# Last stage of a decoder layer: the gate product of two token tiles as seven block products

## What was changed

The turned rows of two tiles, cut in halves of the contraction, are the four blocks m11, m12 (first tile) and m21, m22 (second tile) of a 2x2 block matrix, the weight is four blocks o11 to o22, and the 2x2 block product, eight block products before, is made from seven. VectorE makes the four weight sums (128 x 2048 elements each), GpSimd the four row sums of each pair (128 x 512), VectorE puts the seven products together (five sums of 128 x 512 a pair), ScalarE copies both halves of each turned tile and one product into SBUF. The order of work, the stores, the buffers and the PSUM banks follow from this; for the last pair products 7 and 4 are in two pieces of 256 columns. Outside the stage, four semaphores get names at the top, and the expert stage's item table is allocated in that stage alone.

```diff
+                x1, xn = ([view(arena_w, D * (8 + 2 * j + b), D) for b in (0, 1)] for j in (0, 1))
+                g11, g12, g21, g22 = (view(arena_w, D * 12 + BANK * j, BANK) for j in range(4))
+                x2 = [view(arena_w, D * (16 + b), D) for b in range(4)]
+                junk = view(arena_m, 0, D)
+                xnT = [view(arena_w, D * (14 + b), K, P) for b in (0, 1)] + [view(arena_m, D * (4 + b), K, P) for b in (0, 1)]
+                held = sb("c_held", [P, 3 * BANK + 32], ctx=ctx)
+                w1, w2, w4 = (view(a, D * at, KH, BANK) for a, at in ((arena_m, 1), (arena_m, 6), (arena_w, 20)))
+                r1, r2, r3, r4 = (view(a, at, KH, P) for a, at in ((arena_m, 3 * D), (arena_m, 3 * D + BANK), (held, 0), (held, BANK)))
+                u = held[:, 2 * BANK:3 * BANK]
+                small = held[:, 3 * BANK:3 * BANK + 32]
+                dst = [small[:, 4 * b:4 * b + TOP_K].bitcast(I32) for b in (0, 1)]
+                gts = [small[:, 8 + 4 * b:8 + 4 * b + TOP_K] for b in (0, 1)]
+                ms, rms, rstd = (small[:, 16 + j:17 + j] for j in range(3))
+                o11, o21, o12, o22 = (w_gate[:, k:k + KH, n:n + BANK] for n in (0, BANK) for k in (0, KH))
+                w3 = o12
                 TB = banks[2:4]
+                O = banks[4:8]
+                emb_banks = [banks[at:at + 2] for at in (0, 4, 6, 0, 4, 6, 0, 0)]
+                left, right = slice(0, BANK), slice(BANK, D)
+                halves = (left, right)
+                last = PAIRS - 1
+                ORDERS = [(1, 2, 7, 5, 6, 3, 4)] + [(1, 7, 5, 6, 2, 3, 4)] * (PAIRS - 1)
+
+                def rows(p):
+
+                    return [xnT[(2 * p + t) % 4][:, k:k + KH, :] for t in (0, 1) for k in (0, KH)]
+
+                def ready(p, product):
+
+                    return 7 * p + ORDERS[p].index(product) + 1
+
+                whole = [(slice(0, BANK), O[3])]
+                pieces = [(slice(0, BANK // 2), O[3]), (slice(BANK // 2, BANK), banks[0])]
...
@@ -2452,23 +2464,40 @@
                         def load(n):
                             if n >= 2:
                                 sp.wait_ge(sem("summed"), n - 1)
...
+                        load(3)
+                        for p in range(PAIRS):
+                            if p < last:
+                                load(2 * p + 4)
+                            if p:
+                                store(p - 1, 4, 1, 0, g21, "stored21")
+                            if p < last:
+                                load(2 * p + 5)
+                            store(p, 1, 1, 1, g22, "stored22")
+                            store(p, 2, 0, 0, g11, "stored11")
+                            store(p, 3, 0, 1, g12, "stored12")
+                        for j, (part, _) in enumerate(pieces):
+                            store(last, 4 + j, 1, 0, g21, "stored21", part)
+                        sp.wait_ge(sem("stored22"), 16 * PAIRS)
+                        sp.wait_ge(sem("stored11"), 16 * PAIRS)
+                        sp.wait_ge(sem("stored12"), 16 * PAIRS)
+                        sp.wait_ge(sem("stored21"), 16 * PAIRS + 16)
-                        for n in range(T):
...
+                        def row_sums(p):
+                            m11, m12, m21, m22 = rows(p)
+                            pool.wait_ge(sem("kept"), 4 * p + 4)
+                            for order, (to, a, b, how, product) in enumerate((
+                                    (r3, m11, m21, ALU.subtract, 7), (r1, m21, m22, ALU.add, 5),
+                                    (r2, r1, m11, ALU.subtract, 6), (r4, m12, r2, ALU.subtract, 3))):
+                                if order >= 2:
+                                    pool.wait_ge(sem("rows"), 4 * p + order)
+                                if p:
+                                    pool.wait_ge(sem("prod"), ready(p - 1, product))
+                                pool.tensor_tensor(to, a, b, how).then_inc(sem("rows"), 1)
+
+                        for n in range(4):
+                            gather(n)
+                        row_sums(0)
+                        for p in range(1, PAIRS):
+                            for n in (2 * p + 2, 2 * p + 3):
+                                if n < T:
+                                    gather(n)
+                            row_sums(p)
+
                     @block.vector
                     def _(dve):
                         def sum_rows(n):
                             b = n % 2
-                            if n >= 3:
-                                dve.wait_ge(sem("out"), 2 * (n - 2))
+                            if n >= 4:
+                                dve.wait_ge(sem("out"), 4 * (n // 2 - 2) + (4 if n % 2 else 3))
...
                         def scale(n):
                             dve.wait_ge(sem("rms"), n + 1)
                             dve.reciprocal(rstd, rms).then_inc(sem("rstd"), 1)
+                            if n >= 2:
+                                dve.wait_ge(sem("xnT_psum"), n - 1)
                             dve.wait_ge(sem("rstd"), n + 1)
-                            dve.scalar_tensor_tensor(xn[n % 2], x2[n % 3], rstd, gain_row[:, :], ALU.mult, ALU.mult).then_inc(sem("xn"), 1)
-
-                        def keep(n):
-                            dve.wait_ge(sem("xnT_psum"), n + 1)
-                            dve.tensor_copy(xnT_flat[n % 2][:, halves[1]], TB[1][:, :]).then_inc(sem("xnT_dve"), 1)
-
-                        def finish(n):
-                            b = n % 2
-                            if n == 0:
-                                dve.wait_ge(emb_kept, 2 * T)
-                            if n >= 2:
-                                dve.wait_ge(sem(f"stored{b}"), 32 * (n // 2))
-                            for j, part in enumerate(pieces(n)):
-                                dve.wait_ge(sem("sig"), 2 * n + j + 1)
-                                dve.tensor_tensor(outt[b][:, part], emb[:, n, part], sig[:, part], ALU.mult).then_inc(sem("gated"), 1)
-                                dve.wait_ge(sem("gated"), 2 * n + j + 1)
-                                dve.tensor_tensor(outt[b][:, part], outt[b][:, part], x2[n % 3][:, part], ALU.add).then_inc(sem("out"), 1)
-
+                            dve.scalar_tensor_tensor(xn[n % 2], x2[n % 4], rstd, gain_row[:, :], ALU.mult, ALU.mult).then_inc(sem("xn"), 1)
+
+                        def split(p):
+                            dve.wait_ge(sem("first"), p + 1)
+                            dve.wait_ge(sem("prod"), ready(p, 6))
+                            dve.tensor_tensor(u, O[1][:, :], u, ALU.add).then_inc(sem("sums"), 1)
+                            if p:
+                                dve.wait_ge(sem("stored22"), 16 * p)
+                            dve.wait_ge(sem("sums"), 5 * p + 1)
+                            dve.tensor_tensor(g22, O[2][:, :], u, ALU.add).then_inc(sem("sums"), 1)
+                            dve.wait_ge(sem("sums"), 5 * p + 2)
+                            for part, bank in pieces if p == last else whole:
+                                m = dve.tensor_tensor(g22[:, part], bank[:, part], g22[:, part], ALU.add)
+                            m.then_inc(sem("sums"), 1)
+
+                        def right_of_first(p):
+                            dve.wait_ge(sem("prod"), ready(p, 3))
+                            if p:
+                                dve.wait_ge(sem("stored12"), 16 * p)
+                            dve.tensor_tensor(g12, O[2][:, :], u, ALU.add).then_inc(sem("sums"), 1)
+
+                        def left_of_second(p):
+                            if p:
+                                dve.wait_ge(sem("stored21"), 16 * p)
+                            for j, (part, bank) in enumerate(pieces if p == last else whole):
+                                dve.wait_ge(sem("prod"), 7 * p + 7 + j)
+                                dve.tensor_tensor(g21[:, part], bank[:, part], u[:, part], ALU.add).then_inc(sem("sums"), 1)
+
+                        def finish(n, half, g, gates_made, cols=slice(0, BANK)):
+                            at = slice(half * BANK + cols.start, half * BANK + cols.stop)
+                            dve.wait_ge(sem("sig"), gates_made)
+                            dve.tensor_tensor(g[:, cols], emb[:, n, at], g[:, cols], ALU.mult).then_inc(sem("gated"), 1)
+                            dve.wait_ge(sem("gated"), gates_made)
+                            dve.tensor_tensor(g[:, cols], g[:, cols], x2[n % 4][:, at], ALU.add).then_inc(sem("out"), 1)
+
+                        dve.tensor_tensor(w1, o12, o11, ALU.subtract).then_inc(sem("w_sums"), 1)
+                        dve.wait_ge(sem("w_sums"), 1)
+                        dve.tensor_tensor(w3, o22, o12, ALU.subtract).then_inc(sem("w_sums"), 1)
                         sum_rows(0)
+                        dve.tensor_tensor(w2, o22, w1, ALU.subtract).then_inc(sem("w_sums"), 1)
                         scale(0)
```

(194 more changed lines are left out.)

46 lines of the change are left out of this document (20 added, 26 removed).

## The program it belongs to

```python
# D = 1024, 1024 tokens, f32; ple_dim 256; top 4 of 32 experts
x = x + moe(rmsnorm(x, g_ffn[i]), ...)            # token sum of 4 gated expert rows
ple_gate = jax.nn.sigmoid(rmsnorm(x, g_ple[i]) @ w_ple_gate[i])   # 1024x1024 weight
x = x + ple_gate * (p[i] @ w_ple[i])              # the output
```

## The kernel as it stood

| | |
|---|---|
| time, median | 2406.79 us |
| span of the profiled execution | 2408.7 us |
| PE (TensorE) busy | 2364.5 us, 98% |
| DVE (VectorE) busy | 1334.0 us, 55% |
| ACT (ScalarE) busy | 460.3 us, 19% |
| POOL (GpSimd) busy | 423.7 us, 18% |
| gate products (L2597), all | 111.2 us |
| granted TensorE clock | 1.00 in every stretch from 2200 to 2380 us of the span |

### Profiler output for the unedited kernel

How to read it: one execution, slowest core, us unless ns; L and a number is a source line. 1 busy time by engine, 2 the same in 40 slices (tenths; PEclk the granted TensorE clock), 3 DMA queues, 4 the chain that set the end, 5 groups by cost and what they waited for, 6 DMA issues and landing times. The chain is left out here.

```text
span 2408.7 us, 45402 instructions
## 1 busy us (share of the span) xinstructions
PE 2364.5 (98%) x15700; PEld 1611.2 (67%) x15700; DVE 1334.0 (55%) x2477; ACT 460.3 (19%) x1150; POOL 423.7 (18%) x589
## 2 busy tenths in 40 slices
PE   8999999999998999999999999999999999999999
PEld 6765664444444888888888888888656565555544
DVE  4665674111356654455545554556767677776565
ACT  3434552000022100000000000100212212121332
POOL 2451102121243310001100110010010101011230
PEclk9999999999999999999999999999999999999999
DMA  5000002312052798787888888888999999999462
GB/s 151 27 18 10 1 0 53 122 26 52 22 183 88 265 371 318 285 304 283 288 309 303 285 298 313 303 312 316 331 336 357 326 357 341 341 348 336 162 201 87
DMA packets 255033, 531.84 MB, mean 221 GB/s; under 512 B 17845, under 2 KB 67909, under 8 KB 254950
## 3 DMA queue, kind: packets, MB, share of 16 engines
q1 hardware_dynamic: 222302, 472.57, 55.0%
q0 software_dynamic: 17440, 38.97, 5.3%
q10 hardware_dynamic: 15208, 19.14, 2.2%
HBM read 498.76 MB, written 31.87 MB: 220 GB/s over the span
## 5 line engine op out<-in xcount | busy, mean ns | idle before, releaser
L1923 PEld LDWEIGHTS banks<-arena_a,arena_w 128*128 128x128 f32 x4608 | 562.9, 190 | 7.8 <-issue 6.5
L1923 PE MATMUL banks<-arena_a,arena_w 128*128 128x144 f32 (+7 forms) x4608 | 566.7, 286 | 1.0 <-ACT arena_a L2095 1.0
L1976 PE MATMUL banks<-arena_w,arena_a 128*64 128x256 f32 x2688 | 298.6, 380 | 3.0 <-DVE arena_a L2254 1.7
L1976 PEld LDWEIGHTS banks<-arena_w,arena_a 128*64 128x64 f32 x2688 | 193.3, 137 | 107.3 <-issue 14.1
L2349 DVE TENSOR_SCALAR arena_m<-banks,arena_m 128x160 f32<-128x160 f32 x144 | 55.3, 384 | 305.0 <-PE banks L1923 304.5
L1305 POOL DMA_DIRECT2D arena_m<-slot_tokens x32 | 18.8, 587 | 1024.9 <-issue 1024.9
L2150 ACT ACTIVATE arena_m<-arena_m 128x160 f32<-128x160 f32 x144 | 48.5, 337 | 785.7 <-DVE arena_m L2349 473.9
L1931 PE MATMUL banks<-arena_w,arena_a 128*64 128x256 f32 x1728 | 197.5, 381 | 0.0
L2032 PE MATMUL banks<-arena_w,arena_a 128*128 128x512 f32 x448 | 194.6, 592 | 0.0
L1931 PEld LDWEIGHTS banks<-arena_w,arena_a 128*64 128x64 f32 x1728 | 120.9, 137 | 67.6 <-issue 10.4
L2032 PEld LDWEIGHTS banks<-arena_w,arena_a 128*128 128x128 f32 x448 | 84.0, 190 | 100.4 <-issue 100.4
(11 more groups left out here) (410 smaller groups left out, 3443.2 us busy)
## 6 DMA issues: line engine op xcount, KB each, us to landing
arena_w<-in_w_gate_up_dram SPq DMA_DIRECT2D x128, 2048.0 KB, 12.7
arena_w<-in_w_down_dram SPq DMA_DIRECT2D x32, 4096.0 KB
expert_rows<-arena_a ACTq DMA_DIRECT2D x104, 128.0 KB, 8.6
arena_a<-in_x_dram SPq DMA_DIRECT2D x16, 512.0 KB, 4.8
arena_w<-in_w_in_dram SPq DMA_DIRECT2D x16, 512.0 KB, 5.4
arena_a<-in_b_down_dram SPq DMA_DIRECT2D x14, 512.0 KB, 15.3
expert_rows<-arena_a ACTq DMA_DIRECT2D x28, 192.0 KB
arena_a<-in_b_down_dram SPq DMA_DIRECT2D x72, 64.0 KB
```

The lines of the kernel that those rows point to most:

```text
L1923: m = pe.matmul(GU[f % 3][:, to:to + width], w[c][:, k, at:at + P], xT[:, k, 0:width], start=(k == 0), stop=(k == K - 1), skip_group_check ...
L1976: m = pe.matmul(at[h * TH:(h + 1) * TH, :], x[:, k, :], w[:, k, h * QB:(h + 1) * QB], start=(start and k == 0), stop=(stop and k == KH - 1 ...
```

## Forecast, written ahead of the run

The prediction took TensorE to bound the last stage: 13.7 us saved by fewer products, less waits of 1.3, 0.7, 0.3 and 4.0 and a tail of 0.4, gave -7.0 us. It predicted 2400.0 us, range 2396 to 2405.

## Measured

About level: a run takes 0.14% more time than it did.

| kernel | median, us | ratio to the kernel before, 95% interval |
|---|---|---|
| before | 2407.22 (20 runs) | |
| changed | 2410.92 (20 runs) | 1.0014 [1.0008, 1.002] |

The change was forecast to save 7 us; by the ratio the kernel is 3.4 us slower (0.14%; the medians differ by 3.7), a small but clear difference. One slow run of each kernel (7841 and 3515 us) is left out of the ratio.

A forecast was written before the change was run, and what follows sets the result against it.

The forecast's parts named there:

- The saving by products: Last stage, TensorE: seven block products replace eight, 24.0 us a pair in place of 27.5; four pairs lose 13.7 us.
- The waits that were named: Stage start, TensorE: 1.3 us for ScalarE's copies, 0.7 first product's copy, 0.3 last embedding, some 4 before a first-pair product.
- these eight token sums: First pair, VectorE: sums of tiles 2 and 3 take 10.3 us, part of 13.5 us that stall TensorE some 4.
- the sum itself: Whole last stage: -13.7 + 1.3 + 0.7 + 0.3 + 4.0 + 0.4 = -7.0 us.
- 2.26 us for a row sum: Each pair, GpSimd: four row sums cost at worst 2.26 us each beside a busy VectorE, 9 us a pair.
- VectorE's 22 us a pair: Last stage: VectorE's work per pair, about 22 us, fits beside TensorE's 25.8 from the second pair on.
- The forecast's way to slower: Every pair: GpSimd's and VectorE's sums slow each other, VectorE passes 30 us, time 2412 us; no separate chance given.
- The tail: After the last product: a block sum of 0.4 us joins the end of the stage.

## Afterwards

### Why the prediction was wrong

The main cause of the measured outcome: the seven products save 13.7 us of TensorE's time, and the start of the stage gives back more, by 9.1 us of waits and 6.4 us at half clock. The forecast had these waits but for one of 2.9 us, and nothing of the clock. It was 2400.0 us, 7 us less; measured was 2410.92, 3.7 us more than before by the medians and 3.4 by the ratio (1.0014).

- **The saving by products was right.** Eight instructions take 3.43 us, as forecast; four pairs save 13.7 us.
- **The waits that were named were right in size, the largest partly by luck.** The wait for ScalarE's copies of the first turned tile was forecast at 1.3 and measured 1.2 us, the one for the first product's copy 0.7 and 0.7, for the last embedding 0.3 and 0.3, for the token sums of tiles 2 and 3 about 4 and 4.0. But these eight token sums were priced at 10.3 us, as if nothing slowed them, and they took 11.7; with constants in place of GpSimd's row sums they took 10.8 and the wait was 3.2 us.
- **The term that was missing and largest: the clock.** The step that failed is the sum itself: it counted a wait as its own length and products at full speed behind it. Behind the two long waits (2.9 and 4.0 us) the granted clock stood at 0.50 to 0.64 of 2.4 GHz (0.50 is 1.2 GHz), and two turns and two products took 6.4 us more than at full speed. With transposes of the identity put into the same two waits, and nothing else changed, the clock stayed at 1.00 and both products took 3.7 us in place of 6.2 and 5.5; the first part of the stage was 5.1 us shorter and the whole stage 4.1. The kernel's time fell by only about 2 us (1.0006 [0.9996, 1.0015] of the time before, against 1.0014 [1.0008, 1.002]), which is not clear of noise. The Trainium skill's page "TensorE: Matmul & The Clock Gate", section "What's actually happening", lists two states of this throttle, 1.2 and 2.4 GHz, and the trace agrees (0.50 and 1.00; values between are stretches that hold both).
- **The second missing term: VectorE's weight sums hold GpSimd's first gathers.** The forecast had no term for them. But beside them a GpSimd copy of 0.18 us took 2.24, the first gather 2.85 in place of 0.97, the token sums of tile 0 started late and TensorE waited 2.9 us before its first turn. With these weight sums moved behind the token sums alone, the wait was gone and the half clock behind it too; the stage was 6.8 us shorter and the kernel took 0.9991 [0.9982, 1.0] of the time before, against 1.0014 [1.0008, 1.002]. With the clock's 6.4 us, this wait of 2.9, the wait of 0.4 below and 0.8 for starts behind a wait, the stage's sum of -7.4 us becomes the measured +2.9 within 0.2.
- **The trace of before had a sign of it.** The forecast took 2.26 us for a row sum "at worst" from a group of four GpSimd sums of the same size in the kernel before. That is a mean: two took about 1.25 us, and two took 3.25, each ending about 1 us after a VectorE sum of 128x2048 with both inputs in SBUF, much as the copy and the gather ended with and behind the weight sums. One of the two, VectorE and GpSimd:

```profile
651.08 2.28 DVE L1214 TENSOR_TENSOR arena_w<-arena_w 128x2048 f32<-128x2048 f32 x1
```

```profile
651.24 3.25 POOL L1254 TENSOR_TENSOR arena_m<-arena_w 128x512 f32<-128x512 f32 x1 [6.92 <-DVE arena_w L1187]
```

- **That VectorE's 22 us a pair fit beside TensorE's 25.8 from the second pair on was nearly right.** The 22 us left out that a token sum takes 2.1 us in place of 1.3 beside a row sum of GpSimd, 1.7 to 2.4 us a pair. In the changed kernel this cost one wait of 0.4 us in the later pairs, and replacing the row sums by constants there shortened the stage by 2.8 us and the time by about 2 (1.0006 against 1.0014, not clear of noise). The forecast's way to slower named this mechanism, with VectorE's 22 us passing 30 in every pair and a time of 2412 us. The measured 2410.92 is near that figure by chance: what made the kernel slower was the start. The contention becomes the limit once the start is mended: with the weight sums late, the embedding wait late and an embedding moved, the kernel took 0.9989 [0.998, 0.9998] of the time before, and with the row sums replaced by constants as well, 0.9961 [0.9947, 0.9975].
- **The tail** grew by 0.7 us, where 0.4 was forecast: the last two pieces finish one behind the other on VectorE.

Why operations that share no data hold each other: in this case VectorE's operation always has two inputs in SBUF, and GpSimd's reads SBUF. When GpSimd only wrote (constants in place of the row sums), VectorE's token sums were at 1.28 us again. The page "SBUF — State Buffer" of the Trainium skill, section "Who interferes with whom", gives this rule: a VectorE instruction with two SBUF inputs contends with a GpSimd instruction that reads SBUF, not with one that only writes. The runs agree. The same page's section "SBUF: two separate sides" says that the one of the two that starts first holds the shared pair of ports for its whole instruction; the copy that ended with the 2.31 us weight sum fits that, but no run here tests it by itself.

What stays open: why filling the two waits gained 4.1 us of the stage in a profiled execution but only about 2 us of the time, how the constants' gain splits between the missing contention and GpSimd's shorter instructions, and how much a mended start alone, without the longer overlap with the row sums, would bring. No kernel with real row sums reached the forecast 2400 us, which is 0.997 of the time before.

### What to carry to other kernels

When a change puts a wait of some microseconds into a TensorE that had none, price the clock behind it as well: here waits of 2.9 and 4.0 us cost another 3.2 and 3.1 us. An idle engine isn't free room: look which other engine reads SBUF at that moment, and keep long two-input operations of VectorE away from the GpSimd instructions that start the first gathers. And after mending one wait look at what the earlier start now runs beside; two gains of 6.8 and 4.6 us added up to 6.4 here.

### What the runs showed of the hardware

- A wait of 4.0 us before the same turn cost differently in different kernels: turn and product took 1.24 and 5.06 us with the weight sums late, 1.97 and 5.67 in the changed kernel (1.04 and 3.60 at full clock, by the timeline). A wait of 1.2 us, with the clock at 1.00 on both sides, brought no half clock.
- A GpSimd copy of 128x4 numbers took 0.18 us alone and 2.24 us beside a VectorE sum of 128x2048; a GpSimd sum of 128x512 took 1.27 us alone and 2.1 to 2.4 beside token sums, which themselves went from 1.28 to 2.1 us. Both sides lose.
- GpSimd's constants (128x512, 0.5 us each) slowed VectorE by nothing that these traces show.
